# Opening of a two-block transformer layer: order of the rows of x and the weight chunks, and the engine of one S5 matrix

**Profiler page.** How to read it: one execution, slowest core, us unless ns; L and a number is a source line. 1 busy time by engine, 2 the same in 40 slices (tenths; PEclk the granted TensorE clock), 3 DMA queues, 4 the chain that set the end, 5 groups by cost and what they waited for, 6 DMA issues and landing times. The chain is left out here.

```text
span 3580.3 us, 43633 instructions
## 1 busy us (share of the span) xinstructions
PE 3320.7 (93%) x16199; PEld 2653.6 (74%) x16199; DVE 2121.4 (59%) x3017; ACT 1294.8 (36%) x2260; POOL 1275.6 (36%) x1039
## 2 busy tenths in 40 slices
PE   5799999989899999969999999889899979999998
PEld 3577777776688888747888887675567758888886
DVE  5446664565976767884433545484556475555686
ACT  3523343144433334432223333342741243223344
POOL 4021122112655630125445444371526225455011
PEclk7799999999999999989999999888999999999999
DMA  8621122133233337214465343562025423332652
GB/s 252 229 62 52 44 60 86 49 107 105 78 111 103 100 127 255 83 59 147 109 129 122 117 134 137 157 197 76 32 89 150 156 94 103 118 103 89 209 182 97
DMA packets 342763, 421.59 MB, mean 118 GB/s; under 512 B 21942, under 2 KB 249218, under 8 KB 341002
## 3 DMA queue, kind: packets, MB, share of 16 engines
q1 hardware_dynamic: 335432, 394.98, 35.5%
q0 software_dynamic: 6400, 16.94, 1.8%
q10 hardware_dynamic: 722, 6.89, 0.5%
HBM read 295.63 MB, written 122.45 MB: 117 GB/s over the span
## 5 line engine op out<-in xcount | busy, mean ns | idle before, releaser
L2360 POOL TENSOR_TENSOR up_w_lo<-up_w_sum,up_w_hi 128x512 fp32r<-128x512 f32 x176 | 250.4, 1451 | 343.8 <-ACT up_w_hi L2336 342.0
L3366 POOL TENSOR_TENSOR px_w_lo<-px_w_sum,px_w_hi 128x512 fp32r<-128x512 f32 x138 | 195.6, 1446 | 294.6 <-ACT px_w_hi L3177 294.6
L2360 POOL TENSOR_TENSOR up_w_lo<-up_raw,up_w_hi 128x512 fp32r<-128x512 f32 x132 | 201.4, 1541 | 127.2 <-ACT up_w_hi L2336 127.2
L1936 ACT CAST down_hi<-down_room 128x1024 fp32r<-128x1024 f32 x154 | 160.9, 1052 | 211.9 <-PE ps L2216 133.8
L1940 DVE TENSOR_TENSOR down_lo<-down_room,down_hi 128x1024 fp32r<-128x1024 f32 x154 | 190.0, 1240 | 74.4 <-ACT down_hi L1936 73.2
L2336 ACT CAST up_w_hi<-up_w_sum 128x512 fp32r<-128x512 f32 x176 | 99.7, 614 | 332.4 <-DVE up_w_sum L2349 332.4
L2554 PE MATMUL ps<-h_hi_at,up_w_hi 128*128 128x512 f32 x704 | 192.6, 396 | 24.9 <-DVE h_lo_at L2474 17.9
L768 PE MATMUL ps<-h_hi,stream_hi 128*128 128x512 f32 (+1 forms) x456 | 175.6, 385 | 23.9 <-POOL stream_lo L743 16.6
L2554 PE MATMUL ps<-h_hi_at,up_w_lo 128*128 128x512 f32 x704 | 190.2, 392 | 5.5 <-POOL up_w_lo L2360 5.5
L3177 ACT CAST px_w_hi<-px_w_sum 128x512 fp32r<-128x512 f32 x140 | 79.9, 617 | 306.0 <-DVE px_w_sum L3259 306.0
L2554 PE MATMUL ps<-h_lo_at,up_w_hi 128*128 128x512 f32 x704 | 190.4, 393 | 0.0
(11 more groups left out here) (608 smaller groups left out, 8131.5 us busy)
## 6 DMA issues: line engine op xcount, KB each, us to landing
up_raw<-in_w_up SPq DMA_DIRECT2D x88, 512.0 KB, 4.3
down_room<-hid_kept SPq DMA_DIRECT2D x154, 256.0 KB, 2.9
hid_kept<-up_out SPq DMA_DIRECT2D x44, 512.0 KB, 3.5
down_room<-in_w_down SPq DMA_DIRECT2D x88, 256.0 KB, 4.5
px_raw<-in_w_in SPq DMA_DIRECT2D x38, 512.0 KB, 5.3
proj_kept<-xT SPq DMA_DIRECT2D x34, 512.0 KB, 6.1
px_raw<-in_w_gate SPq DMA_DIRECT2D x32, 512.0 KB, 5.4
gates_kept<-xT SPq DMA_DIRECT2D x32, 512.0 KB, 6.0
```

The costliest lines, as they stand in the source:

```text
L1936: nc.scalar.copy(hi[:, u % R], both(u)).then_inc(hi_made, 1)
L2360: nc.gpsimd.tensor_tensor(w_lo[:, s, :], source(t, i), w_hi[:, s, :].bitcast(F32), ALU.subtract).then_inc(lo_made, 1)
L3366: nc.gpsimd.tensor_tensor(self.w_lo[:, s, :], self.source(t, i), self.w_hi[:, s, :].bitcast(F32), ALU.subtract).then_inc(self.lo_made, 1)
```

**Timings so far.**

| what | value |
|---|---|
| time, median of 3 | 3585.42 us |
| profiled execution | 3582.12 us, span 3580.3 us |
| TensorE matmul busy | 3320.7 us (93%) |
| VectorE, ScalarE, GpSimd busy | 2121.4, 1294.8, 1275.6 us |
| last VectorE instruction of the opening | starts 173.35 us, 0.17 us long |
| first matmul of the next stage | 181.28 us |

**Task.**

```python
sh_a, sc_a, g_a, sh_f, sc_f, g_f = jnp.split(
    (jax.nn.silu(c) @ w_ada[l] + b_ada[l])[:, None, :], 6, axis=-1)
csh_a, csc_a, cg_a, csh_f, csc_f, cg_f = jnp.split(
    jax.nn.silu(c_ctx) @ w_ada[l] + b_ada[l], 6, axis=-1)
hc = modulate(rmsnorm(ctx, norm_mix[l]), csh_a, csc_a)
hx = modulate(rmsnorm(x, norm_mix[l]), sh_a, sc_a)
...
```

**Patch.** The loop has one chunk to a block for 10 blocks, and the other 14 chunks (`LATE`) follow in a loop of their own. x rows are issued up to four blocks ahead. In the late loop the chunks use four slots, two of them the room of the rows and of the staging buffer, free by then. The modulation and rounding of `h` on ScalarE go between the late chunks, and so do the S5 products on TensorE. VectorE makes `bpre` in six pieces between the blocks, where GpSimd made it on its own.

```diff
+    LATE = list(range(NBA, CH))
...
-        slot_of = [g % 5 if g < CH - 2 else g - CH + 2 for g in range(CH)]
+        slot_of = [g % 5 if g < NBA else (0, 1, 6, 5)[(g - NBA) % 4] for g in range(CH)]
...
-        PE_S5 = {2: 1, 5: 1, 6: 1, 7: 2, 8: 1, 9: 1, 10: 1, 11: 1}
-        DVE_S5 = {0: 2, 1: 1, 2: 2, 3: 2, 4: 2, 5: 1, 6: 2, 8: 1, 9: 1, 10: 1, 11: 1}
-        ACT_S5 = {0: 1, 1: 1, 5: 2, 6: 1, 7: 2, 8: 1}
+        DVE_S5 = {0: 2, 1: 1, 9: 1, **{b: 2 for b in range(2, 9)}}
+        ACT_S5 = {0: 1, 1: 1}
+        PE_LATE = {0: 1, 1: 1, 2: 1, 3: 1, 5: 1, 7: 1, 9: 1, 11: 1}
+        ACT_LATE = {0: 1, 1: 1, 2: 1, 3: 1, 4: 1, 9: 1}
...
# SyncE
-                load_x(1)
                 load_wa(0)
-                load_wa(1)
-                load_x(2)
-                for g in range(2, 5):
+                for n in range(1, 4):
+                    load_x(n)
+                    load_wa(n)
+                load_wa(4)
+                for b in range(NB):
+                    sp.wait_ge(raw_dve, b + 1)
+                    sp.wait_ge(raw_act, b + 1)
+                    sp.dma_start(x_saved[:, :, b * P:(b + 1) * P], stage[:, b % 2]).then_inc(saved[b % 2], 16)
+                    if b + 4 < NBA:
+                        load_x(b + 4)
+                    if b + 5 < NBA + 2:
+                        load_wa(b + 5)
+                for g in LATE[2:]:
                     load_wa(g)
...
# TensorE
-                    mod(2 * b)
-                    mod(2 * b + 1)
-                    some(s5pe, PE_S5.get(b, 0))
+                    if b < NBA:
+                        mod(b)
+                    if b == 2:
+                        some(s5pe, 1)
+                for i, g in enumerate(LATE):
+                    mod(g)
+                    some(s5pe, PE_LATE.get(i, 0))
...
# ScalarE
+                for i, g in enumerate(LATE):
+                    mod_row(g)
+                    if i < DK:
+                        modulate(i, 0, T, 0)
+                        modulate(i, T, TC, 1)
+                        rounding(i)
+                    some(s5act, ACT_LATE.get(i, 0))
...
# S5Tables: pool() goes, and dve() has after the copies of ct
+        for j, (first, second, op) in enumerate(((pre, pim, ALU.subtract), (pim, pre, ALU.add))):
+            tt(bpre[:, j], half(0), back(first), ALU.mult)
+            yield
+            tt(tmpb, half(1), back(second), ALU.mult)
+            yield
+            tt(bpre[:, j], bpre[:, j], tmpb, op)
+            dve.nop().then_inc(self.b_ready, 1)
+            yield
```

More of the change, by code:

```diff
@@ L334, in opening @@
         ss, rs, diag = c.sb("x_ss", [P, NBA], tmp), c.sb("x_rs", [P, NBA], tmp), c.sb("x_diag", [P, 2, P], tmp)
-        slot_of = [g % 5 if g < CH - 2 else g - CH + 2 for g in range(CH)]
-        chunk_of = lambda g: wa[:, slot_of[g]] if slot_of[g] < 2 else more_wa[:, slot_of[g] - 2]
+        slot_of = [g % 5 if g < NBA else (0, 1, 6, 5)[(g - NBA) % 4] for g in range(CH)]
+        slots = [wa[:, s] for s in range(2)] + [more_wa[:, s] for s in range(3)]
+        slots += [io_rows[:, s * 2 * D:(s + 1) * 2 * D].rearrange("p (k n) -> p k n", k=DK) for s in range(2)]
+        chunk_of = lambda g: slots[slot_of[g]]
         uses = lambda g: slot_of[:g].count(slot_of[g])
@@ L344, in opening @@
             c.sem("op_" + n) for n in ("vec_loaded", "vec_turned", "vec", "sc", "cleared", "picked", "dt"))
-        row_loaded, saved, wa_loaded = ([c.sem(f"op_{n}{s}") for s in range(count)] for n, count in (("rows", 4), ("saved", 2), ("wa", 5)))
+        row_loaded, saved, wa_loaded = ([c.sem(f"op_{n}{s}") for s in range(count)] for n, count in (("rows", 4), ("saved", 2), ("wa", 7)))
         rooted, inverted, raw_turned, raw_dve, raw_act, n_turned, n_dve, n_act, squared = (
@@ L356, in opening @@
         N_VEC = len(groups) + len(conv) + 3
-        PE_S5 = {2: 1, 5: 1, 6: 1, 7: 2, 8: 1, 9: 1, 10: 1, 11: 1}
-        DVE_S5 = {0: 2, 1: 1, 2: 2, 3: 2, 4: 2, 5: 1, 6: 2, 8: 1, 9: 1, 10: 1, 11: 1}
-        ACT_S5 = {0: 1, 1: 1, 5: 2, 6: 1, 7: 2, 8: 1}
-        LAST = NBA + (CH - 2 * NBA) // 2
+        DVE_S5 = {0: 2, 1: 1, 9: 1, **{b: 2 for b in range(2, 9)}}
+        ACT_S5 = {0: 1, 1: 1}
+        PE_LATE = {0: 1, 1: 1, 2: 1, 3: 1, 5: 1, 7: 1, 9: 1, 11: 1}
+        ACT_LATE = {0: 1, 1: 1, 2: 1, 3: 1, 4: 1, 9: 1}
         def some(gen, n):
@@ L372, in load_wa @@
                         sp.wait_ge(mod_summed, max(x for x in range(g) if slot_of[x] == slot_of[g]) + 1)
+                    elif slot_of[g] == 5:
+                        sp.wait_ge(n_turned, NBA)
+                        sp.wait_ge(squared, NBA)
+                    elif slot_of[g] == 6:
+                        for n in range(2):
+                            sp.wait_ge(saved[n], 16 * (NB // 2))
                     sp.dma_start(chunk_of(g), w[:, :, g * WC:(g + 1) * WC]).then_inc(wa_loaded[slot_of[g]], 16)
@@ L387, in _ @@
                 assert at == used[0]
-                load_x(1)
                 load_wa(0)
-                load_wa(1)
-                load_x(2)
-                for g in range(2, 5):
-                    load_wa(g)
[L394 to L405, removed]
+                for n in range(1, 4):
[11 more added lines that the diff above has]
+                for g in LATE[2:]:
+                    load_wa(g)
+                sp.dma_start(ones[:, :], io["k_ones"]).then_inc(ones_loaded, 16)
                 sp.wait_ge(ones_loaded, 16)
@@ L466, in _ @@
                 constants()
-                for b in range(LAST):
+                for b in range(NBA + 1):
                     if 0 < b < NBA:
                         raw(b)
-                    if 0 < b <= NBA:
+                    if b:
                         scaled_block(b - 1)
-                    mod(2 * b)
-                    mod(2 * b + 1)
-                    some(s5pe, PE_S5.get(b, 0))
+                    if b < NBA:
[5 more added lines that the diff above has]
+                    some(s5pe, PE_LATE.get(i, 0))
                 turn(CH - 1)
@@ L538, in _ @@
                         inverse(b)
-                    if b == EARLY // 2:
+                    if b == NBA - 1:
                         early()
                     some(s5dve, min(pieces, 1))
-                for k in (0, 2, 4, 5, 6):
+                for k in (0, 2, 4):
                     rest(k)
+                some(s5dve, 1)
+                rest(5)
+                some(s5dve, 1)
+                rest(6)
                 for _ in s5dve:
@@ L607, in _ @@
                         scaled_block(b - 1)
-                    mod_row(2 * b)
-                    mod_row(2 * b + 1)
+                    mod_row(b)
                     some(s5act, ACT_S5.get(b, 0))
+                scaled_block(NBA - 1)
                 act.wait_ge(ada_early, 1)
[L612 to L615, removed]
                 act.wait_ge(n_dve, NBA)
[L617 to L624, removed]
+                for i, g in enumerate(LATE):
[5 more added lines that the diff above has]
+                    some(s5act, ACT_LATE.get(i, 0))
                 for _ in s5act:
@@ L631, in _ @@
                 prep.load(pool)
-                prep.pool(pool)
                 for k in (1, 3, 7):
@@ L4064, in __init__ @@
         (self.a_ready, self.v_ready, self.pw_arg, self.pw_ready, self.ph_ready, self.cs_ready, self.c_turned, self.c_taken,
-         self.b_ready, self.bbar_ready, self.b_turned, self.b_taken, self.cp_ready, self.k_summed, self.k_taken) = (
-            c.sem("s5_" + n) for n in ("prep_act", "prep_dve", "pw_arg", "pw", "phase", "cs", "c_turned", "c_taken", "b", "bbar",
+         self.b_ready, self.b_turned, self.b_taken, self.cp_ready, self.k_summed, self.k_taken) = (
+            c.sem("s5_" + n) for n in ("prep_act", "prep_dve", "pw_arg", "pw", "phase", "cs", "c_turned", "c_taken", "b",
                                        "b_turned", "b_taken", "cp", "k_sum", "k_taken"))
@@ L4126, in act @@
         yield
[L4128 to L4143, removed]
     def dve(self, dve):
@@ L4217, in dve @@
         tt(pim[:, :, :], pim[:, :, :], powl[:, :, :], ALU.mult)
-        dve.nop().then_inc(self.bbar_ready, 1)
         step(nc.vector.tensor_copy(self.s5["decay"][:, :], powl[:, :, S5_L]))
@@ L4228, in dve @@
         yield
+        bpre, tmpb = self.bpre, self.tmpb
+        block = [P, QT, S5_L, SC]
+        back = lambda p: p[:, :, S5_L - 1::-1].unsqueeze(3).to_broadcast(block)
+        half = lambda j: bb[:, j].unsqueeze(2).to_broadcast(block)
+        for j, (first, second, op) in enumerate(((pre, pim, ALU.subtract), (pim, pre, ALU.add))):
[6 more added lines that the diff above has]
+            yield
         shape = [P, QT, POW, SC]
```

**Predicted.** No single engine was taken to bound the opening; blocks ending near 88 us, 49 us of late transfers and 5 us for the clock gave 142 us instead of 173.5 us, so 31 us less: 3554 us, range 3541 to 3570 us.

**Outcome.** Run time stayed within half a per cent, up by 0.50%.

The changed kernel takes 3603.73 us (median of six runs, 3594.89 to 3607.75) against 3583.3 us for the kernel before beside it: ratio 1.0050, 95% interval 1.0037 to 1.0064. By the ratio it is slower by about 18 us (the medians lie 20 us apart), where 31 us less were forecast. Its profiled execution took 3598.61 us with a span of 3596.8 us.

What follows compares the result with a forecast made beforehand.

Steps and rivals of the forecast that it cites:

- the late loop taken as bound by transfers: Late loop behind the blocks: 11 chunks (11.5 MB) and 6.4 MB of S5 stores take 49 us at 368 GB/s.
- The clock: TensorE in the late loop: S5 products take 6.13 us at the lower clock against 3.24 us; 5 us allowed.
- the 45 us of the forecast: Late loop: TensorE needs about 45 us there at full clock, beside 49 us of transfers.
- The blocks: Opening's ten blocks: 7 to 8 us each, two VectorE passes plus copies and scaling; start about 25 us, end near 88 us.
- VectorE's passes: Blocks: GpSimd's four costly passes become six VectorE passes of about 2.3 us, 14 us in all, without the slowing neighbour.
- the 142 us of the forecast: End of the opening: near 142 us instead of 173.5 us.
- The sentence on the other side: Late loop serial on TensorE, about 80 us, blocks 11 us each; opening ends near 200 us, kernel about 3610 us; chance 0.03.
- Nothing behind the opening changes: Stages after the opening: unchanged, so the opening's 31 us leave the total, giving 3554 us.

**Why the prediction was wrong.**

**The main cause.** The change gathered 14 weight chunks, ScalarE's modulation and S5's work of TensorE into one loop behind the blocks, and that loop is a serial line: 85 us long, so that the opening ends at 184 us instead of 173.5 us and the kernel is slower by 0.5%. With S5's work of TensorE taken out of that loop (its transposes moved among the blocks, its kernel products left out) the opening ended at 151 us and the ratio to the kernel before fell from 1.0050 to 0.9953. With the transposes alone moved it was 1.0012; with the products alone left out, 1.0012. Runs without the products show what they cost; they do not do the kernel's whole work.

**The failed step: the late loop taken as bound by transfers.** The prediction put 11 remaining chunks and the S5 stores at 49 us of transfers, said that TensorE needs about 45 us at full clock, and allowed 5 us for the lower clock: 54 us. TensorE's waits for ScalarE stood in the sum at nothing. The loop took 85 us. TensorE waited for no transfer in it; it waited 15.8 us for ScalarE's copies of the S5 transposes and 3.0 us for its copies of the rows, and worked 66.9 us, most of that at half clock. Work and waits add up to the loop's time, because `turn`, `mod`, S5's piece and ScalarE's copies release one another in turn; they do not run beside each other.

**The clock was under-priced.** The prediction had the row: a piece of S5's products takes 6.13 us at the lower clock and 3.24 us at the higher one. It allowed 5 us. All four pieces ran at 6.1 us, and from 133 to 184 us the granted clock was 0.50, the 1.2 GHz level, with TensorE busy 48.03 of 51 us. What came before was three waits of 4 to 5 us for ScalarE and one of 2.5 us. With unused products in those waits the clock stayed at 1.00 until 148 us, three of the four pieces took 3.24 us, the opening ended 17 us earlier and the ratio was 1.0008 instead of 1.0050, although TensorE had more to do. By that run's lengths at the higher clock (3.24 us for each of four pieces, 1.07 us for a chunk and 0.61 us for a turn, fourteen of each, 1.1 us for each of four transpose pieces) the loop's work is an estimated 41 us, near the 45 us of the forecast. Against the 66.9 us measured, the lower clock cost about 26 us, not 5 us. The Trainium skill (TensorE: Matmul & The Clock Gate, "HAM oscillation — how this bites in real kernels") describes a clock that falls back in the gaps between matmuls; the run with products in the gaps agrees, with 3.24 us before a gap of 3.85 us and 6.13 us behind it. Long gaps are not the whole of it: with the transposes moved out of the loop and no wait there above 1.73 us, a chunk still went from 1.07 us to 1.94 us and all four pieces ran at the lower clock. So it is shown that unused products in the waits keep the clock up, and not that shorter waits do.

**The blocks ended 10 us later than forecast.** They ended at 98.6 us instead of 88 us. Here the forecast's own figures do not add up: ten blocks of 7 to 8 us behind a start of 25 us end at 95 to 105 us, not 88 us. That the measured end lies in there is partly luck. Only two blocks were through when the first pass for the matrix began at 44.19 us, after small S5 operations on VectorE, behind which TensorE had waited 9.01 us for its copy of the rows. The other eight took 6.3 us each on average (47.64 to 98.30 us), less than forecast:

```profile
44.37 1.94 PE L436 MATMUL ps<-ident,more_rows 128*128 128x128 f32 x8 [9.01 <-DVE io_rows L521]
47.64 3.79 PE L445 MATMUL ps<-x_diag,more_rows 128*128 128x128 f32 x16 [1.33 <-DVE x_diag L513]
...
95.03 3.27 PE L445 MATMUL ps<-x_diag,io_rows 128*128 128x128 f32 x16
```

```profile
40.00:98.00 58.00, 40.27 (x307) 33.96 (x308) 50.99 (x58) 18.90 (x41) 0.00 (x0) 0.77 0.65 210
```

VectorE was busy 51.0 of the 58 us from 40 to 98 us, so it does bound the blocks there, as said. With the matrix back on GpSimd in the new order the blocks ended only 1.6 us earlier and the kernel took 3593.65 us, ratio 1.0037 (1.0022 to 1.0052).

**What was right.** VectorE's passes took 2.28 us each (forecast 2.3 us), and the pass that had taken 6.15 us beside GpSimd took 2.55 us. The Trainium skill (SBUF — State Buffer, "SBUF: two separate sides") says that a VectorE operation with two inputs and a GpSimd operation that reads exclude each other; both lengths agree with that. With VectorE's part alone put into the kernel before, the opening ended 5.8 us earlier and the time was the same (ratio 0.9989, 0.9977 to 1.0002). An opening much shorter than before is also within reach of the transfers: with the serial work out of the loop it came down to 151 us, 9 us above the 142 us of the forecast, in a run that leaves the kernel products out. No run that does all of the work was clearly faster than the kernel before.

**The sentence on the other side came close.** The prediction gave 0.03 to a slower kernel, and the way that it named for it was a late loop serial on TensorE at the lower clock, about 80 us, behind blocks of 11 us each, with a time of 3610 us. The loop took 85 us and the kernel 3603.73 us; only its slow blocks did not come. So the prediction had seen the mechanism and weighed it far too low.

**What stays open.** "Nothing behind the opening changes" is not exact. In the profiled executions 12.1 us of the changed kernel's 16.5 us arise before the next stage's first product, and 4.4 us later. With S5's work taken out of the late loop, 21.1 us were gained at that point and 8.7 us at the end. More than half of that loss lies in the mLSTM stage, whose line from the first to the last product with `ml_v` took 105.0 us before and 112.2 us there (107.7 us in the changed kernel). Its first 52 us in the kernel before and its first 56 us in that run:

```profile
643.00:695.00 52.00, 50.24 (x361) 43.01 (x361) 26.82 (x72) 7.98 (x28) 11.23 (x11) 0.97 0.02 7
```

```profile
623.00:679.00 56.00, 54.24 (x326) 46.20 (x326) 23.58 (x63) 7.80 (x28) 9.96 (x10) 0.79 0.03 11
```

The start of that stage had a granted clock of 0.79 instead of 0.97. With VectorE's part alone in the kernel before it was 0.79 too, so it also comes about without a late loop. There is one trace of each kernel, and the executions of one kernel spread over 10 to 17 us; why that stage gets one clock or the other was not tried.

**What to carry to other kernels.**

When work is gathered into one loop behind another, add up what each round does in a row on all engines that release one another, and compare that sum with the transfers; a busy share of each engine alone does not bound such a loop. Price TensorE's work there at the lower clock, unless a trace of the same sequence shows the higher one: here the clock fell behind waits of 4 to 5 us, and behind waits of under 2 us as well. Small pieces of TensorE that hang on another engine's copies can be cheaper threaded among blocks that are bound by a third engine than in a loop of their own: here moving four of them ended the opening 19 us earlier.

**What the runs showed of the hardware.**

TensorE stayed at a granted clock of 0.50 for 51 us while it was busy 48.03 us of them, with weight chunks, turns of two columns and products with 16 rows of output. The same instructions, in the same order, ran at 1.00 from 128 to 148 us in the run whose waits ahead of them had been filled. So a line of such instructions can keep either level, and in these traces the level depended on what TensorE had done before: 1.00 behind products of 128x512 in the waits, until a wait of 3.85 us; 0.50 behind waits of 2.5 to 5 us; and 0.50 also behind chunks and turns with waits of at most 1.73 us. The Trainium skill (TensorE: Matmul & The Clock Gate, "What's actually happening") says that activity releases the throttle; on these 51 us the measurement differs, and it decides.
